# Hybrid two-layer trunk: layer 1's norm, the turn of the hidden block in later experts, and the store, in another order

## What was changed

Three things are reordered.

1. At the start of a layer ScalarE normalises the second tile of x and VectorE the first. In layer 1 ScalarE makes the high part of the first weight piece behind that, and no longer ahead of the squares; VectorE makes that piece's remainder behind hT_lo.
2. In the experts after the first, and in the loop, TensorE turns h of panel 0 straight behind the scatter, and no longer behind the first quarter of gate panel 1. The wait for `sg_made` ahead of gate panel 1 falls away there.
3. The result goes out in four transfers of 128 x 512, each when its sum is made, in place of two of 128 x 1024.

```diff
@@ SyncE, the end
-            for t in range(NT):
-                sp.wait_ge(finished, t + 1)
-                sp.dma_start(out[0, t * P:(t + 1) * P, :], x[:, t, :]).then_inc(stored, 16)
-            sp.wait_ge(stored, 32)
+            for half in range(2):
+                for t in range(NT):
+                    sp.wait_ge(finished, 2 * half + t + 1)
+                    cs_ = slice(half * N, (half + 1) * N)
+                    sp.dma_start(out[0, t * P:(t + 1) * P, cs_], x[:, t, cs_]).then_inc(stored, 16)
+            sp.wait_ge(stored, 64)
@@ TensorE, ffn (turn_late=True by default; expert_block passes turn_late=not copied)
-                    if kind == "gate" and i == 1 and at_ == 0:
+                    if turn_late and kind == "gate" and i == 1 and at_ == 0:
                         pe.wait_ge(S["sg_made"], before["sg_made"] + hidden_past + 1)
...
-                    if kind == "gate" and i == 1 and at_ == 0:
+                    if turn_late and kind == "gate" and i == 1 and at_ == 0:
                         turn_hidden(0)
...
                         if kind == "up" and i == 0:
                             if before_turn:
                                 before_turn()
+                            if not turn_late:
+                                turn_hidden(0)
@@ TensorE, the start of a layer
-                    passed(pe, "normed", t + 1)
+                    passed(pe, ("normed", "second_normed")[t], 1)
@@ ScalarE, the start of a layer
                 act.activation(small[:, 511:512], small[:, 511:512], ACT.Sqrt)
-                if L:
-                    act.wait_ge(S["panel_done"], len(DENSE.order))
-                    lead_mixer(1)
                 for t in range(NT):
                     ...
                     act.activation(vs[:, t, :], x[:, t, :], ACT.Square, accum_out=ss[:, t:t + 1]).then_inc(S["squared"], 1)
                 passed(act, "mean_made", 1)
                 act.activation(rs[:], ss[:], ACT.Sqrt).then_inc(S["rooted"], 1)
+                passed(act, "mean_inverted", 1)
+                act.activation(xn[:, 1, :], x[:, 1, :], ACT.Copy, scale=rs[:, 1:2]).then_inc(S["second_normed"], 1)
+                if L:
+                    act.wait_ge(S["panel_done"], len(DENSE.order))
+                    lead_mixer(1)
@@ VectorE, the start of a layer
-                if L:
-                    rest_mixer(1)
                 passed(dve, "squared", 2)
                 root_mean(ss[:], D, EPS, S["mean_made"])
                 passed(dve, "rooted", 1)
-                link(dve.reciprocal(rs[:], rs[:]))
-                for t in range(NT):
-                    dve.tensor_scalar(xn[:, t, :], x[:, t, :], rs[:, t:t + 1], None, ALU.mult).then_inc(S["normed"], 1)
+                dve.reciprocal(rs[:], rs[:]).then_inc(S["mean_inverted"], 1)
+                passed(dve, "mean_inverted", 1)
+                dve.tensor_scalar(xn[:, 0, :], x[:, 0, :], rs[:, 0:1], None, ALU.mult).then_inc(S["normed"], 1)
@@ VectorE, add_outputs (halves_signal=(1,) by default, (0, 1) for the last sums)
-                    if half:
+                    if half in halves_signal:
                         ins.then_inc(signal, 1)
```

More of the change, by code:

```diff
@@ L318 @@
 EACH_LAYER = {
-    "squared": 2, "mean_made": 1, "rooted": 1, "normed": 2, "conv_made": 6, "silu_made": 6, "dt_neg": 1, "dt_log": 1,
+    "squared": 2, "mean_made": 1, "rooted": 1, "normed": 1, "mean_inverted": 1, "second_normed": 1, "conv_made": 6, "silu_made": 6, "dt_neg": 1, "dt_log": 1,
     "a_exp": 1, "adt_made": 1, "tail_made": 1, "cs_exp": 2, "xs_made": 2, "xd_made": 1, "decay_made": 8, "mt_made": 8,
@@ L584, in hybrid_trunk @@
             "yT_hi_made", "yT_lo_made", "hi_made", "lo_made", "piece_used", "panel_done", "hT_hi_made", "hT_lo_made",
-            "first_tile_made", "picked", "w_picked", "y_hi_made", "gathered", "xg_made", "xg_hi_made", "xg_lo_made", "wpickT_full", "wpickT_made",
+            "first_tile_made", "mean_inverted", "second_normed", "picked", "w_picked", "y_hi_made", "gathered", "xg_made", "xg_hi_made", "xg_lo_made", "wpickT_full", "wpickT_made",
             "y_copied", "scattered", "added", "dt_exp",
@@ L908, in _, with ffn @@
             hsplit, ssplit, ysplit = both(hT_hi, hT_lo), both(ssd_hi, yT_lo), both(yT_hi, yT_lo)
-            def ffn(split, tiles, slot_of, lhs, acc, before, before_turn=None, before_down=None, past=0, in_first=None):
+            def ffn(split, tiles, slot_of, lhs, acc, before, before_turn=None, before_down=None, past=0, in_first=None,
+                    turn_late=True):
                 n_panels = len(split.widths)
@@ L1351, in expert_block @@
                 ffn(MOE, 1, moe_slot, lambda kk, t: (xg_hi[:, kk, :], xg_lo[:, kk, :]), lambda t, half: ps[:, 4 + half],
-                    before, before_turn, before_down, past, in_first)
+                    before, before_turn, before_down, past, in_first, turn_late=not copied)
             pe.wait_ge(S["fn_made"], 2)
@@ L2317, in rest_of_y, with add_outputs @@
                                       ALU.subtract).then_inc(S["y_copied"], 1)
-            def add_outputs(signal, scattered, weight):
+            def add_outputs(signal, scattered, weight, halves_signal=(1,)):
                 for j in range(4):
@@ L2434, in _ @@
             rest_of_y(0)
-            add_outputs(finished, 0, weights_before(n_items))
+            add_outputs(finished, 0, weights_before(n_items), (0, 1))
 _INS = ["x", "mix_norm_g", "w_in", "conv_w", "conv_b", "dt_bias", "a_log", "d_skip", "ssd_norm_g", "sgu_ln_g",
```

## The program it belongs to

```python
def swiglu(x, wg, wu, wd):
    return (jax.nn.silu(x @ wg) * (x @ wu)) @ wd

for i in range(2):
    h = rms_norm(x, mix_norm_g[i])
    proj = h @ w_in[i]                      # 1024 x 8112
    ...                                     # SSD, gMLP and attention branches, gated and summed to merged
    x = x + merged @ w_out[i]
    h = rms_norm(x, ffn_norm_g[i])
    if i == 0:
        x = x + swiglu(h, ffn_w_gate[0], ffn_w_up[0], ffn_w_down[0])      # width 2816
    else:
        logits = h @ router_w[0]
        ...                                 # top 2 of 8 for each token, softmax of the two
        for e in range(8):
            x = x + combine[:, e:e + 1] * swiglu(h, moe_w_gate[0][e], moe_w_up[0][e], moe_w_down[0][e])   # width 3584
```

## Baseline

| | before |
|---|---|
| time, median of 3 (lowest to highest) | 1963.91 us (1963.55 to 1964.14) |
| the profiled execution's own time | 1964.1 us |
| its span in the trace | 1962.3 us |
| PE busy | 1916.8 us, 98% |
| DVE busy | 1527.4 us, 78% |
| ACT busy | 1267.2 us, 65% |
| a later expert, 1063.0 to 1187.6 us: PE / DVE / ACT busy | 123.46 / 113.82 / 92.23 us of 124.60 |
| the same stretch: DMA share, GB/s, granted TensorE clock | 0.96, 354, 1.00 |

### One profiled run, no edit

The page is one execution under the profiler, slowest core; times in us unless marked ns, Lnnn a source line. Parts: engine busy times, 40 slices in busy tenths (PEclk is TensorE's granted clock), DMA queues, the critical chain, the costliest instruction groups (busy, mean ns, idle before and its releaser), DMA issues.

```text
span 1962.3 us, 24203 instructions
## 1 busy us (share of the span) xinstructions
PE 1916.8 (98%) x9498; PEld 1604.5 (82%) x9498; DVE 1527.4 (78%) x1914; ACT 1267.2 (65%) x1608; POOL 1.2 (0%) x9
## 2 busy tenths in 40 slices
PE   6999999999999999999999999999999999999998
PEld 6788888788889688888788888888888888888787
DVE  6777676654458767665698998989989899898897
ACT  4766574544346655764577777777767777677775
POOL 0000000000000000000000000000000000000000
PEclk9999999999999999999899999999999999999999
DMA  6445334554454435247699998999999999999891
GB/s 224 157 143 170 131 108 156 174 206 173 151 185 136 169 129 172 86 166 278 244 374 347 350 375 324 373 345 353 375 339 360 356 342 367 357 350 355 325 377 48
DMA packets 220037, 497.84 MB, mean 254 GB/s; under 512 B 8630, under 2 KB 14996, under 8 KB 219668
## 3 DMA queue, kind: packets, MB, share of 16 engines
q1 hardware_dynamic: 219924, 496.29, 70.8%
HBM read 495.22 MB, written 1.05 MB: 253 GB/s over the span
## 4 chain that ended last, share of the span: by engine, by line
PE 74%; DVE 4%; ACT 1%; DMA 0%; issue 0%; POOLq 0%; DVEq 0%; PEldq 0%; PEld 0%; ACTq 0%
PE ps L955 12%; PE ps L957 12%; PE ps L956 12%; PE ps L946 6%; PE ps L944 6%; PE ps L945 6%; PE ps L1017 4%; PE ps L1019 4%; PE ps L1018 3%; PE ps L1315 2%; PE ps L922 1%; DVE w_lo L1771 1%; PE ps L898 1%; DVE x L2325 1%; PE ps L1086 1%; PE ps L1085 1%
## 5 line engine op out<-in xcount | busy, mean ns | idle before, releaser
L1771 DVE TENSOR_TENSOR w_lo<-piece,w_hi 128x1024 fp32r<-128x1024 f32 (+1 forms) x742 | 854.6, 1212 | 73.3 <-ACT w_hi L1381 72.8
L1381 ACT ACTIVATE w_hi<-piece 128x1024 fp32r<-128x1024 f32 (+1 forms) x742 | 733.8, 1049 | 76.9 <-PE ps L946 37.8
L955 PE MATMUL ps<-w_hi,xg_hi 128*128 128x512 f32 x896 | 354.5, 396 | 11.4 <-DVE w_lo L1771 8.2
L957 PE MATMUL ps<-w_hi,xg_lo 128*128 128x512 f32 x896 | 349.3, 390 | 0.0
L956 PE MATMUL ps<-w_lo,xg_hi 128*128 128x512 f32 x896 | 348.7, 389 | 0.0
L1835 DVE TENSOR_TENSOR w_lo<-piece,mixer_hi 128x1024 fp32r<-128x1024 f32 (+1 forms) x192 | 229.1, 1214 | 104.4 <-ACT mixer_hi L1435 104.0
L1435 ACT ACTIVATE mixer_hi<-piece 128x1024 fp32r<-128x1024 f32 (+1 forms) x192 | 198.7, 1051 | 147.4 <-PE ps L1019 113.1
L944 PE MATMUL ps<-w_hi,hid_hi 128*128 128x512 f32 x536 | 209.4, 391 | 1.5 <-DVE hid_lo L1811 1.5
L946 PE MATMUL ps<-w_hi,hid_lo 128*128 128x512 f32 x536 | 208.7, 389 | 0.0
L945 PE MATMUL ps<-w_lo,hid_hi 128*128 128x512 f32 x536 | 208.5, 389 | 0.0
L955 PEld LDWEIGHTS ps<-w_hi,xg_hi 128*128 128x128 f32 x896 | 168.3, 188 | 48.8 <-issue 13.3
(11 more groups left out here) (289 smaller groups left out, 2443.1 us busy)
## 6 DMA issues: line engine op xcount, KB each, us to landing
piece<-in_moe_w_gate SPq DMA_DIRECT2D x56, 2048.0 KB, 8.7
piece<-in_moe_w_up SPq DMA_DIRECT2D x56, 2048.0 KB, 8.7
piece<-in_moe_w_down SPq DMA_DIRECT2D x56, 2048.0 KB, 8.4
piece<-in_w_in SPq DMA_DIRECT2D x30, 2048.0 KB, 9.2
piece<-in_ffn_w_gate SPq DMA_DIRECT2D x5, 2048.0 KB, 7.8
piece<-in_ffn_w_up SPq DMA_DIRECT2D x5, 2048.0 KB, 7.8
piece<-in_ffn_w_down SPq DMA_DIRECT2D x5, 2048.0 KB, 8.2
piece<-in_w_br_ssd SPq DMA_DIRECT2D x4, 2048.0 KB, 8.6
```

Source lines behind the costliest of these rows:

```text
L955: pe.matmul(b, a_hi, hi[:, cs_], start=(kk == 0), stop=False)
L957: last = pe.matmul(b, a_lo, hi[:, cs_], start=False, stop=(kk == KD - 1))
L1381: act.activation(hi, slots[s][:, at_:at_ + n], ACT.Copy).then_inc(S["hi_made"], 1)
L1771: dve.tensor_tensor(w_lo[s][:, at_:at_ + n], slots[s][:, at_:at_ + n], hi.bitcast(F32), ALU.subtract).then_inc(S["lo_made"], 1)
```

## Measured

New time over old: 0.9936, so faster.

| | before | after |
|---|---|---|
| time, median of 4 (lowest to highest) | 1964.03 us (1963.55 to 1965.38) | 1952.24 us (1949.72 to 1953.85) |
| the profiled execution's own time | 1964.1 us | 1949.72 us |
| its span in the trace | 1962.3 us | 1947.9 us |
| a later expert, gather to gather | 124.60 us (PE busy 123.46) | 123.20 us (PE busy 123.20) |
| TensorE's waits on a split weight of the experts | 8.8 us in 9 | 0.8 us in 2 |

The ratio of the times is 0.9936, with a 95% interval of 0.9924 to 0.9948: faster by 11.8 us. The profiled execution of after is the quickest of its four, so its trace shows 14.4 us and not 11.8.

The account below looks back on a forecast made before the run. The product engine was taken as the limit, busy 123.46 of 124.60 us per later expert, so only idle time can be won. Terms 7.7 + 2.0 + 0.6 = 10.3 us gave 1953.7 us, range 1951.3 to 1957.0.

Parts of the forecast that it names:

- VectorE's chain at the start of a later expert: Later experts' start: turning h straight behind the scatter moves VectorE's chain 1.36 us forward, so TensorE's split-weight wait goes; 7.7 us.
- The transfers: In the experts: transfers, busy 96% of an expert, could keep part of the 7.7 us; no separate chance given.
- seven experts at about 1.1 us, 7.7 us: Later experts: TensorE's wait on a split weight, about 1.1 us in each of seven, goes; 7.7 us won.
- The turn would come too early for h: Later experts: h some 2 us late, TensorE loses 7 x 2 = 14 us against 10.3 won, 1968 us; chance of slower 0.03.
- Layer 1: Layer 1's start: squaring first brings turns 3.0 us earlier; with the 1.23 us remainder behind hT_lo, first products about 2.0 us earlier.
- Layer 0: Layer 0's start: it keeps its chain there, so the gain is 0.
- The store: End: last transfer carries 256 KB for 512 KB and two start earlier; of its 2.8 us wait an estimated 0.6 us won.

## Looking back

### Why the prediction was right, and which terms were too small

The forecast of 1953.7 us stood 1.5 us from the measured 1952.24 us (1964.03 us before, ratio 0.9936, 0.9924 to 0.9948), inside its range of 1951.3 to 1957.0. That it came so close is luck in part: the work taken away was 13.6 us for the 10.3 forecast, and TensorE's granted clock (1.00 is full speed) took part of the difference back.

**Main cause: VectorE's chain at the start of a later expert.** The forecast said that an earlier turn of the hidden block h on TensorE brings VectorE's next three tasks (the low part hid_lo, the four sums into x, the remainder of the next weight piece) forward by a quarter panel, so that TensorE's wait for that remainder goes. That is what happened: such waits fell from 8.8 us in nine times to 0.8 in two, and the step from expert to expert from 124.57 to 123.22 us (six steps, 747.40 to 739.29 us). Two runs show the cause. With the turn moved alone each of the six steps measured 123.23 us (the kernel 1957.77 us beside 1964.87). With the turn left late and VectorE's four sums made over 8 of 512 columns only, 0.62 us in place of 2.71, they measured 123.16 us (1955.78 us). The first moves the chain, the second shortens it, and both end within 0.07 us of the same step; the turn's place between TensorE's products is not the cost. The transfers, which might have kept part of the gain, took none: they were busy 0.98 of the six steps, and no wait there names one.

**The step that was mis-sized: "seven experts at about 1.1 us, 7.7 us".** Each gave 1.35 us, 9.5 us for seven (8.11 in six steps, 1.37 in the eighth item of the quickest trace). The forecast took the idle time of the wait for its whole price. A product's row lasts 0.39 us, but in a stream the next one starts 0.23 us after it; so idle time counted from the end of the row leaves out 0.16 us. Before, the products on either side of the wait of 1.14 us, whose own first product starts at 1098.12:

```profile
1096.59 0.39 PE L957 MATMUL ps<-w_hi,xg_lo 128*128 128x512 f32 x1
...
1098.43 0.40 PE L956 MATMUL ps<-w_lo,xg_hi 128*128 128x512 f32 x1
```

From 1096.59 to 1098.12 are 1.53 us in place of 0.23: 1.30 us lost. The first product behind it then took 0.47 us and a step of 0.31, another 0.08 us. That makes 1.38 us, and the run with short sums, whose step fell by 1.41 us, bears it out. The earlier turn moves the chain by 1.36 us, which all but covers that. Counted the other way: PE's busy time in one expert fell from 123.46 to 123.20 us with the same products, so 0.26 of the 1.40 us that the stretch lost had stood as busy time. This agrees with the Trainium skill, "TensorE: Matmul & The Clock Gate", section "Step-by-step: what each phase is for": the drain of one product overlaps the fill of the next, and a product by itself costs more than one in a stream (here a row of 0.39 us at a step of 0.23).

**The turn would come too early for h.** The forecast named this as the strongest way to the other side: h late by 2 us in each expert, 14 us lost. It did not happen: the last scatter product started at 1086.35 us, the turn at 1086.59, one product's step later, since VectorE had finished h at 1086.33.

**Layer 1: forecast 2.0 us, measured 3.0.** The mechanism held: the filler products' end released the turns, which came 3.0 us earlier against the last dense product. The remainder of the first weight piece, now made behind hT_lo (1.23 us), was to take 1.0 us of that back, and TensorE does now wait 1.33 us for it. What was left out is that the turns became quicker. Before, TensorE stood idle for 2.86 us ahead of them, the granted clock in 570 to 580 us was 0.83, and the 16 turns took 3.34 us. After, nothing stood between the filler and the turns, the clock in the same window was 1.00, and they took 1.91 us. The same holds in the other executions: behind an idle 2.7 to 3.1 us the turns took 2.88 to 3.52 us, and 1.91 without it. So hT_lo was whole 5.59 us after the turns' start, for 6.55 before, and turns to first product came out at 6.88 us, as before's 6.85. With this part alone the kernel took 1961.00 us beside 1964.87 (ratio 0.9982, 0.9973 to 0.9992).

**Layer 0: forecast 0.** It holds for the work. The quickest execution lost 0.9 us there with the clock at 0.70 in 20 to 30 us for before's 0.83, and so did the kernel with the turn moved alone, whose layer 0 is that of before (566.92 us, 0.70); another execution of the changed kernel, again at 0.83, was through the dense block at 566.06 us, as before was at 566.04.

**The store: forecast 0.6 us, measured 1.1.** SyncE's wait behind the last issue fell from 2.8 to 1.7 us. With the store alone the time was 1962.90 us beside 1964.87, but the interval, 0.9982 to 1.0001, takes in 1, so the size rests on the trace. The 0.6 was an estimate without a row behind it. In the quickest execution 0.5 us of the 1.1 does not show, because the last scatter took 3.64 us for 3.13, with the clock at 0.54 for 0.63.

**Where the rest went.** Taken away were 9.5 + 3.0 + 1.1 = 13.6 us, and 11.8 were measured (9.6 on another occasion, 1954.09 beside 1963.70). The clock moved the time both ways. In the quickest execution the stretch from layer 1's first product to the first expert's end took 480.35 us for before's 482.61, though the change takes no work out of it: the first gather (the 32 products that collect the first expert's tokens) ran in 3.82 us at a clock of 1.00, for 5.30 us at 0.71, which is 1.5 of these 2.3 us. In an execution of 1954.1 us the work was as quick, 739.37 us for six steps against 739.29, but that stretch took 484.00 us, with the gather at 0.57, and the eighth item 126.93 for 125.34, with the clock at 0.86 for 1.00 at its start. So what the wait's end had won in the eighth item, 1.37 us, was lost there.

### What to carry to other kernels

Where one engine waits once in each of many equal items for the end of another engine's chain, look for the idle time ahead in that chain: bringing its first link forward is worth as much as making its links shorter. Price such a wait on TensorE from start to start, less the ordinary step, plus the slower first product behind it, and not by the idle time that the row shows. And where filler products bridge a wait, have the work behind them ready when they end: here the 16 turns took 3.34 us behind an idle 2.86 us, and 1.91 us without it.

### What the runs showed of the hardware that had not been expected

The same gather of 32 products took 3.82, 5.30 and 6.57 us in three executions, two of them of the same kernel, with the granted clock at 1.00 in the shortest, the level of 2.4 GHz, and at 0.57 in the longest, most of it at that of 1.2 GHz. In all three TensorE had done the small routing products and then stood idle for 1.1 us ahead of it. The kernel with only the start of a layer reordered had 3.82 us too, and the whole change 6.57 and 6.55 us on another occasion, so that order does not decide it; what made the clock rise earlier is open.

At the start of the eighth item, behind an idle 1.84 us in every trace, the clock was 0.86 over the 12.5 us behind it in four of five executions with the shorter step, which cost some 1.6 us each, and 1.00 in the fifth and in all three with the longer one. Whether that is chance or comes with the shift of some microseconds was not tried. For a change of 0.6% this counts: the changed kernel's own times span 4 us, a third of its gain.
